# Hybrid RWKV-7 and attention layer on eight cores: weights of the next stage loaded into places of the stage before

## The edit

Attention's eight rows of w_in are loaded by SyncE, once the last RWKV projection is done, into eight buffers that take the place of the RWKV weights (w_in_bf). After the border they are only scaled; the tables EB and EBm then go to the same place. The zeroing of ones64, kmeta and kz moves from VectorE to GpSimd, ahead of the w_out loads, and TensorE waits for it only at its first scores. The FFN tiles are laid out so that the w_up blocks wu0 to wu5 lie on tables 0 and 1, and wu6 to wu15 on w_at_bf, uTc, sqb, qf, rs and utc. GpSimd loads the first six blocks during attention from the third chunk (50) on, one transfer of 8 per step (five steps a chunk), and the ten others from chunk 63 on, 8 transfers per step, after each step's work. The last six blocks and w_down are loaded after the second border as before.

```diff
@@ @@
     es_c = contextlib.ExitStack()
     sb = alloc(es_c)
+    eall = sb("eall", [128, 9216])
+    wsc = [eall[:, i * NAB * 128:(i + 1) * NAB * 128] for i in range(8)]
+    EB = [eall[:, i:i + 2048].rearrange("p (g c) -> p g c", g=2) for i in (0, 2048, 6144)]
+    EBm = [eall[0:16, i:i + 1024].rearrange("p (g c) -> p g c", g=2) for i in (4096, 5120, 8192)]
     w_at = sb("w_at_bf", [128, 8, NAB * 128], BF16)
+    uTc = sb("uTc", [128, 8, 512], BF16)
+    sqb = [sb("sqb%d" % i, [128, 512]) for i in range(2)]
+    qf = [sb("qf%d" % i, [128, 512]) for i in range(3)]
+    rs = [sb("rs%d" % i, [128, 512]) for i in range(3)]
+    utc = [sb("utc%d" % i, [128, D], BF16) for i in range(2)]
     w_out = sb("w_out_bf", [128, 8, D], BF16)
...
-    wsc = [xrc[i][:, 0:NAB * 128] for i in range(2)]
...
     es_b = contextlib.ExitStack()
     sb = alloc(es_b)
-    wu = [sb("wu%d" % i, [128, 8, 256], BF16) for i in range(NFC)]
+
+    u2T = [sb("u2T%d" % i, [128, 8, 514], BF16) for i in range(2)]
+
+    hal = [sb("hal%d" % i, [128, 88]) for i in range(2)]
+    st2_all = sb("st2", [128, 8])
+    st2 = [st2_all[:, 4 * i:4 * i + 4] for i in range(2)]
+    cb = sb("cb", [128, 56])
+
+    wu = [sb("wu%d" % i, [128, 8, 256], BF16) for i in range(6)]
+    nw = sb("nw", [128, D])
+    hb = [sb("hb%d" % i, [128, D]) for i in range(2)]
+
+    wu += [sb("wu%d" % i, [128, 8, 256], BF16) for i in range(6, NFC)]
...
@@ rwkv_sp @@
             load(xi)
+        q.wait_ge(*p_pj[PROJ_SEQ[-1]])
+        for dk in range(8):
+            ld_wa.done(e.dma_start(out=wsc[dk], in_=w_in_d[dk * 128:(dk + 1) * 128, NRB * 128:(NRB + NAB) * 128]), dk if dk < 7 else "end")
         pass_end(e, q, "sp", 0)
@@ @@
+    EARLY_WU, LATE_WU = 6, 10
+
+    def fetch_wu(e, q, count, blocks):
+
+        for n in range(q.fetched, min(q.fetched + count, 8 * blocks)):
+            fc, dk = n // 8, n % 8
+            ins = e.dma_start(out=wu[fc][:, dk, :], in_=w_up_d[fc, dk * 128:(dk + 1) * 128, :])
+            ld_wu[fc // 3].done(ins, "end" if dk == 7 and (fc % 3 == 2 or fc == NFC - 1) else (fc, dk))
+            q.fetched = n + 1
@@ attn_pe @@
-        q.wait_ge(*set_c["end"])
         q.wait_ge(*wc_act[6])
         q.wait_ge(*wc_dve[7])
...
                 if k == 0:
+                    q.wait_ge(*set_c["end"])
@@ attn_act @@
         for dk in range(0, 8, 2):
-            ins = e.activation(out=w_at[:, dk, :], in_=wsc[0], func=AF.Copy, scale=pc[:, N1 + dk:N1 + dk + 1])
-            wc_act.done(ins._wait_ge(*ld_wa[0][dk]), dk)
+            ins = e.activation(out=w_at[:, dk, :], in_=wsc[dk], func=AF.Copy, scale=pc[:, N1 + dk:N1 + dk + 1])
+            wc_act.done(ins._wait_ge(*ld_wa["end"]), dk)
@@ attn_dve @@
-        e.memset(ones64[:, :], 1.0)
-        e.memset(kmeta[:, :, :, :], 0.0)
-        for i in range(3):
-            for g in range(2):
-                for hf in range(2):
-                    ins = e.memset(kz[i][g][hf][:, :], 0.0)
-        set_c.done(ins, "end")
         for dk in range(1, 8, 2):
-            ins = e.tensor_scalar(out=w_at[:, dk, :], in0=wsc[1], scalar1=pc[:, N1 + dk:N1 + dk + 1], scalar2=None, op0=ALU.mult)
-            wc_dve.done(ins._wait_ge(*ld_wa[1][dk]), dk)
+            ins = e.tensor_scalar(out=w_at[:, dk, :], in0=wsc[dk], scalar1=pc[:, N1 + dk:N1 + dk + 1], scalar2=None, op0=ALU.mult)
+            wc_dve.done(ins._wait_ge(*ld_wa["end"]), dk)
@@ attn_pool @@
+        e.memset(ones64[:, :], 1.0)
+        e.memset(kmeta[:, :, :, :], 0.0)
+        for i in range(3):
+            for g in range(2):
+                for hf in range(2):
+                    ins = e.memset(kz[i][g][hf][:, :], 0.0)
+        set_c.done(ins, "end")
         q.wait_ge(*set_c["end"])
         for dk in range(8):
             ld_wo.done(e.dma_start(out=w_out[:, dk, :], in_=w_out_d[dk * 128:(dk + 1) * 128, :]), dk if dk < 7 else "end")
...
             if ch is not None and k in (1, 2):
                 weigh(ch, k - 1)
+            if ch == CSB[-1][0] and k == 0:
+                q.wait_ge(*p_v[NT - 1, c_n(NT - 1) - 1])
+                q.wait_ge(*qk[NT - 1, 5])
+            if ch is None and prev is None:
+                continue
+            if ch is None or ch >= CSB[-1][0]:
+                fetch_wu(e, q, 8, EARLY_WU + LATE_WU)
+            elif ch >= HALO_CH + 2:
+                q.wait_ge(*sc_p[HALO_CH + 1, 1, 1])
+                q.wait_ge(*sc_m[HALO_CH + 1, 1])
+                fetch_wu(e, q, 1, EARLY_WU)
@@ attn_sp @@
-        load(0)
+        for xi in range(3):
+            load(xi)
         ld_gd.done(e.dma_start(out=grd[:, :], in_=grd_d[:, :]))
-        for dk in range(8):
-            if dk >= 2:
-                q.wait_ge(*(wc_dve if dk % 2 else wc_act)[dk - 2])
-            ld_wa[dk % 2].done(e.dma_start(out=wsc[dk % 2], in_=w_in_d[dk * 128:(dk + 1) * 128, NRB * 128:(NRB + NAB) * 128]), dk)
-            if dk < 5:
-                load(dk + 1)
+        for xi in range(3, 6):
+            load(xi)
+        q.wait_ge(*wc_act[6])
+        q.wait_ge(*wc_dve[7])
         for v in range(3):
             table(v)
@@ ffn_pool @@
-        for fc in range(NFC):
-            for dk in range(8):
-                ins = e.dma_start(out=wu[fc][:, dk, :], in_=w_up_d[fc, dk * 128:(dk + 1) * 128, :])
-                ld_wu[fc // 3].done(ins, "end" if dk == 7 and (fc % 3 == 2 or fc == NFC - 1) else (fc, dk))
+        fetch_wu(e, q, 8 * NFC, NFC)
```

More of the change, by code:

```diff
@@ L68, in __init__ @@
         self.seen = {}
+        self.fetched = 0
     def wait_ge(self, sem, value):
@@ L257, in build_program @@
     xrc = [sb("xrc%d" % i, [128, D]) for i in range(3)]
-    utc = [sb("utc%d" % i, [128, D], BF16) for i in range(2)]
     stc = sb("stc", [128, 16])
[L260 to L263, removed]
     qn = [sb("qn%d" % p, [128, 4, 512], BF16) for p in range(2)]
@@ L271, in build_program @@
     rden = sb("rden", [128, 512])
-    EB = [sb("EB%d" % v, [128, 2, 1024]) for v in range(3)]
-    EBm = [sb("EBm%d" % v, [16, 2, 512]) for v in range(3)]
     grd = sb("grd", [128, 392])
     gst = sb("gst", [128, 160])
-    wsc = [xrc[i][:, 0:NAB * 128] for i in range(2)]
     print("[mem] attention pass free bytes/partition:", nc.sbuf_bytes_remaining)
@@ L283, in build_program @@
     sb = alloc(es_b)
-    wu = [sb("wu%d" % i, [128, 8, 256], BF16) for i in range(NFC)]
+    u2T = [sb("u2T%d" % i, [128, 8, 514], BF16) for i in range(2)]
[7 more added lines that the diff above has]
+    wu += [sb("wu%d" % i, [128, 8, 256], BF16) for i in range(6, NFC)]
     w_dn = sb("w_dn_bf", [128, NFC, D], BF16)
     cw = sb("cw", [128, 44 * 3])
-    cb = sb("cb", [128, 44])
-    u2T = [sb("u2T%d" % i, [128, 8, 514], BF16) for i in range(2)]
-    nw = sb("nw", [128, D])
     actT = sb("actT", [128, NFC, 512], BF16)
-    hb = [sb("hb%d" % i, [128, D]) for i in range(2)]
     hd = [sb("hd%d" % i, [128, D]) for i in range(2)]
     u2tok = [sb("u2tok%d" % i, [128, D], BF16) for i in range(2)]
-    hal = [sb("hal%d" % i, [128, 88]) for i in range(2)]
-    st2 = [sb("st2_%d" % i, [128, 4]) for i in range(2)]
     cA = [sb("cA%d" % i, [128, 512]) for i in range(2)]
@@ L1103, in build_program @@
     NT = len(CSB)
-    ld_wa = [dsig("ld_wa%d" % i) for i in range(2)]
+    ld_wa = dsig("ld_wa")
     ld_wo = dsig("ld_wo")
@@ L1109, in build_program @@
     ld_gd = dsig("ld_gd")
-    set_c, g_wb, g_mx, g_sh = on("dve_guard", 4)
+    set_c, = on("pool_setc", 1)
+    g_wb, g_mx, g_sh = on("dve_guard", 3)
     g_sk, = on("act_guard", 1)
@@ L1754, in ffn_sp @@
         ld_cf.done(e.dma_start(out=cw[:, :], in_=cw_d[:, :]), "cw")
-        ld_cf.done(e.dma_start(out=cb[:, :], in_=cb_d[:, :]), "end")
+        ld_cf.done(e.dma_start(out=cb[:, 0:44], in_=cb_d[:, :]), "end")
         for i, (kind, ci) in enumerate(H_ORDER):
```

## What the kernel has to compute

```python
def rwkv7_step(S, inp):
    r, w, k, v, a, b = inp
    sa = jnp.einsum('bhij,bhj->bhi', S, a)
    S = S * w[:, :, None, :] + sa[..., None] * b[:, :, None, :] + v[..., None] * k[:, :, None, :]
    y = jnp.einsum('bhij,bhj->bhi', S, r)
    return S, y

# swa_mixer (8 query heads, 2 key heads of 64; window 128; 16 meta keys; T5 bias; sinks)
    q = rms_norm(q.reshape(B, L, ATTN_Q_HEADS, ATTN_HEAD_DIM), q_norm_w)
    k = rms_norm(k.reshape(B, L, ATTN_KV_HEADS, ATTN_HEAD_DIM), k_norm_w)
...
    s = jnp.concatenate([s_meta, s_band], axis=-1).astype(jnp.float32) * scale + bias.astype(jnp.float32)
    s = jnp.where(mask_all, s, MASK_VALUE)
    m = jnp.maximum(jnp.max(s, axis=-1, keepdims=True), sink)
    e = jnp.exp(s - m)
    prob = (e / (jnp.sum(e, axis=-1, keepdims=True) + jnp.exp(sink - m))).astype(v.dtype)
    o = (jnp.einsum('bhgnqm,bmhd->bnqhgd', prob[..., :N_META], meta_v)
         + jnp.einsum('bhgnqk,bnkhd->bnqhgd', prob[..., N_META:], vband))

def conv_ffn(u, w_up, conv_w, conv_b, w_down):
    hid = u @ w_up
    hid = (hid * conv_w[0] + shift_right(hid, 1) * conv_w[1]
           + shift_right(hid, 2) * conv_w[2] + conv_b)
    gate, val = jnp.split(hid, 2, axis=-1)
    return (jax.nn.silu(gate) * val) @ w_down

def reference(x, ...):      # x (2, 8192, 1024), float32
...
        u = rms_norm(h, norm1_w[layer])
        p = u @ w_in[layer]
        y_rwkv = rwkv7_mixer(p[..., :RWKV_IN], ...)
        y_attn = swa_mixer(p[..., RWKV_IN:], ...)
        h = h + jnp.concatenate([y_rwkv, y_attn], axis=-1) @ w_out[layer]
        u = rms_norm(h, norm2_w[layer])
        h = h + conv_ffn(u, w_up[layer], conv_w[layer], conv_b[layer], w_down[layer])
    return h[:, N_META:]
```

## Where the time went without the edit

| | us |
| --- | --- |
| median of 3 runs | 3041.9 |
| lowest and highest run | 3039.77 and 3082.57 |
| the profiled execution's own time | 3032.8 |
| its slowest core's span (core 2) | 3031.3 |
| spans of the 8 cores | 3003.7 to 3031.3 |

### Its profile

How to read it: one execution, slowest core, us unless ns; L and a number is a source line. 1 busy time by engine, 2 the same in 40 slices (tenths; PEclk the granted TensorE clock), 3 DMA queues, 4 the chain that set the end, 5 groups by cost and what they waited for, 6 DMA issues and landing times.

```text
span 3031.3 us, 85756 instructions; the slowest of 8 cores (3003.7 to 3031.3 us)
## 1 busy us (share of the span) xinstructions
PE 2148.3 (71%) x35553; PEld 1320.4 (44%) x35684; DVE 1710.5 (56%) x2840; ACT 1717.1 (57%) x3460; POOL 715.5 (24%) x1166
## 2 busy tenths in 40 slices
PE   2577777777777777766666666626788566979797
PEld 1355545554555556544444444413334233434343
DVE  2666556655666556565666665622333267586774
ACT  3667767766777767666655665425554244344331
POOL 0322212221222213121122111002222391121121
PEclk9778887788777777877787787758899789989999
DMA  5000010000100000000000000060110394201101
GB/s 147 29 30 3 30 30 31 17 16 30 30 30 3 30 30 10 17 16 16 16 16 16 16 2 2 2 199 14 42 56 35 80 172 92 70 20 65 35 35 42
DMA packets 57018, 119.34 MB, mean 39 GB/s; under 512 B 7008, under 2 KB 30560, under 8 KB 56640
## 3 DMA queue, kind: packets, MB, share of 16 engines
q1 hardware_dynamic: 26112, 93.96, 9.3%
q0 software_dynamic: 30528, 19.90, 5.0%
HBM read 116.42 MB, written 17.30 MB: 44 GB/s over the span
## 4 chain that ended last, share of the span: by engine, by line
PE 38%; DVE 24%; ACT 21%; issue 12%; DMA 3%; POOL 1%; SPq 0%; DVEq 0%; ACTq 0%; POOLq 0%
PE pb L501 11%; PE pcq L534 6%; PE pcq L1602 4%; ACT utok L718 2%; PE pb L1233 2%; PE pcq L1224 2%; DVE TT L939 2%; PE pb L1184 2%; DVE NL L928 2%; PE pb L1602 2%; DVE At L912 2%; PE pbf L552 1%; DVE t L901 1%; ACT NL L791 1%; DVE t L914 1%
## 5 line engine op out<-in xcount | busy, mean ns | idle before, releaser
L501 PE MATMUL pb<-uT,w_in_bf 128*128 128x256 bf16 (+2 forms) x1815 | 349.0, 353 | 58.2 <-ACT lwbuf L729 38.3
L501 PEld LDWEIGHTS pb<-uT,w_in_bf 128*128 128x128 bf16 x1872 | 190.8, 109 | 199.3 <-issue 99.6
L738 ACT ACTIVATE tmp<-pb,pc 128x256 f32<-128x256 f32 (+2 forms) x234 | 131.8, 567 | 254.7 <-PE pb L501 253.8
L939 DVE TENSOR_TENSOR TT<-pcq,TT 128x512 bf16<-128x512 f32 x325 | 209.5, 682 | 92.8 <-PE pcq L534 92.3
L534 PE MATMUL pcq<-NL 64*64 64x64 bf16 x9360 | 223.5, 206 | 42.9 <-DVE S L967 23.8
L534 PEld LDWEIGHTS pcq<-NL 64*64 64x64 bf16 x9360 | 199.1, 121 | 107.3 <-issue 102.2
L1034 POOL COPY carry<-tmp 128x1 f32<-128x1 f32 x234 | 43.5, 186 | 846.3 <-ACT tmp L738 845.8
L1594 PE MATMUL pcq<-u2T,wu 128*128 128x512 bf16 x914 | 217.1, 387 | 18.2 <-DVE hal L1697 12.5
L534 PE MATMUL pcq<-TT,NL 64*64 64x64 bf16 x5200 | 151.7, 207 | 83.6 <-ACT NL L791 44.8
L791 ACT ACTIVATE NL<-pcq 128x512 bf16<-128x512 f32 x325 | 190.1, 597 | 8.1 <-PE pcq L534 7.3
L534 PEld LDWEIGHTS pcq<-TT,NL 64*64 64x64 bf16 x5200 | 128.6, 122 | 117.5 <-issue 105.4
(11 more groups left out here) (248 smaller groups left out, 5345.1 us busy)
## 6 DMA issues: line engine op xcount, KB each, us to landing
xb<-xl SPq DMA_DIRECT2D x65, 512.0 KB, 3.8
hb<-hmid SPq DMA_DIRECT2D x33, 512.0 KB, 3.6
wu<-w_up POOLq DMA_DIRECT2D x176, 64.0 KB, 6.9
xbc<-xl SPq DMA_DIRECT2D x18, 512.0 KB, 6.5
hmid<-xrc SPq DMA_DIRECT2D x17, 512.0 KB, 2.8
out<-hb SPq DMA_DIRECT2D x16, 512.0 KB, 2.7
w_dn_bf<-w_down POOLq DMA_DIRECT2D x22, 256.0 KB, 17.9
kbuf<-w_in SPq DMA_DIRECT2D x4, 896.0 KB, 6.1
```

The costliest lines, as they stand in the source:

```text
L501: ins = e.matmul(b[:, 0:W], w_in[:, dk, cc * 128:(cc + 1) * 128], uT[:, dk, 0:W], start=(dk == 0), stop=(dk == 7))
L738: ins = e.activation(out=tmp[z % 2][:, 1:W + 1], in_=ringP["pj", t, cc][:, 0:W], func=AF.Copy, scale=pc[:, MU + cc:MU + cc + 1])
L939: ins = e.tensor_tensor(out=TT[x][n][:, :, :], in0=two(ringC["T", ch, lev]), in1=TT[x][o][:, :, :], op=ALU.add)
```

## On the chip

Change in run time: -0.51%.

| | before | after |
| --- | --- | --- |
| median, us | 3041.86 | 3035.87 |
| lowest, highest run | 3035.53, 3100.09 | 3016.85, 3079.44 |
| the profiled execution's own time | 3032.8 | 3025.47 |
| its slowest core's span | 3031.3 (core 2) | 3023.6 (core 7) |

The ratio of after to before is 0.9949, with a 95% interval from 0.9925 to 0.9974: 3041.9 x 0.9949 = 3026 us, 16 us less than before. The medians hold runs in which the cores of one die ran longer at a lower granted clock, and the ratio leaves out the longest of them but keeps five of the changed kernel (3036 to 3051 us, granted clock 0.79 to 0.81 on a die), without which its median is 3022 us, so the gain of 16 us is if anything too small.

The account below looks back on a forecast made before the run. The first border was taken to wait for attention's weight rows, the second for its hidden-state chain, with VectorE and ScalarE setting the pace after 2443. Sum: 3041.9 - 29 - 1 + 2 + 1 = 3015 us, range 3003 to 3030.

Parts of the forecast that it names:

- The first border: From RWKV pass to attention: weight rows loaded before the border bring the first token square from 2013.39 to about 1984, 29 us gained.
- the rest: Left at the first border: four scalings of 1.04 us, three token chunks and guard table (7 us plus latency), guard chain 3 us.
- The 80 late issues: Last two attention chunks: loading 80 pieces costs GpSimd 0.53 us each, 42 us, but it can run ahead: 2 us lost.
- strongest way to a slower time: Attention: GpSimd's issues delay meta weighting 2 us in each of 15 chunks, 20 more in the last two: 3065 us.
- The second border: 2402 to 2443: hidden-state load, square, norm, next load end it, not w_up; loads stay as crowded, gain about 1 us.
- The clock: Whole kernel: a busier TensorE may be granted a little less clock, 1 us lost.

## Review

### Why the prediction was right, and where its sum was off

**What was forecast and what came.** The forecast was 3015 us, 27 us less than before, with a range from 3003 to 3030. The ratio of 0.9949 makes it about 3026 us, 16 us less, inside the range and on the side forecast. The kernel got faster because attention's weight rows are in place when attention begins (30 us less at the first border), and by only 16 us because 80 weight transfers issued by GpSimd at the end of attention cost 13 us. The total is off by 11 us, and nearly all of that is this one term.

**The first border: right.** The forecast gave 29 us for loading attention's eight weight rows during the RWKV pass. Measured on all cores, the time from the end of that pass to attention's first token square fell from 40.6 to 10.6 us, by 30.0. With this part alone the kernel took 0.9900 of before (0.9884 to 0.9916), some 30 us less. The forecast named the rest rightly too: the guard table, landing behind three token chunks, is what ScalarE last waits for (7.77 us).

**The 80 late issues: the term of the sum that was mis-sized.** The forecast put 2 us on loading ten w_up blocks in the last two attention chunks, with the reason that GpSimd can run ahead of the others. They cost 13 us (the time from the last score matmul to the first hidden-state load, 37.6 us with them and 24.4 without), nearly half of what the first border gave. Without them the kernel took 0.9899 of before (0.9876 to 0.9922), with them 0.9949 (0.9925 to 0.9974); with the first border put back and the w_up loads in attention kept, it took 1.0074 (1.0033 to 1.0115), longer than before. There are two parts:

- 7.4 us in the last chunks. The price of an issue was right (0.53 us: 32 of them took 16.95 us), and so was the idea of running ahead, but only up to a point. GpSimd's program is in order, and the weighing of chunk 64's first meta scores stands behind 32 issues. Before, it waited 10.5 us for those scores; that slack is all that it can run ahead by. 17 us of issues did not fit in it, and 8 more issues, 4.3 us, stand before the second weighing. The second weighings of the two chunks moved from 14.0 to 23.4 us apart, and the output projection, which follows the weighted values, ended 7.4 us later. The forecast had named this delay as its strongest way to a slower time, with 30 us over the earlier chunks and 20 in the last two: over the earlier ones nothing was lost (367.8 us to the last score matmul, before 368.0).
- 5.5 us at the border. All engines wait there for GpSimd's drain, which ended 8.56 us after its last issue; before, it ended 0.73 us after GpSimd's last instruction, long before the last store opened the border. The forecast had no term for this. The drain's length follows the number of transfers issued since the drain before, not how near they lie: 0.58 us with 6, 0.73 with 8, 4.65 with 56, 5.79 with 70, and 8.40 to 8.56 with 136 to 198, the same on nearly every core. With only the six early blocks loaded in attention it took 4.65 us, but it ended some 15 us before the last store landed and cost nothing. After the change it costs time because GpSimd was also late: its last issue ended 0.7 us behind the last matmul, and the drain 4.1 to 4.7 us after the last store had landed.

With each late transfer cut to a quarter of its bytes, both parts stayed (37.8 us from the last score to the first hidden-state load, against 37.6; the same 16.96 and 9.33 us). So it is not traffic, and not landing either, for the last transfer had landed some 5 us before the drain ended. The Trainium skill, "DMA: Bandwidth & Descriptors", section "SWDGE vs HWDGE vs iDMA", says that for transfers issued from GpSimd a core of that engine computes the descriptors in software. By that rule an issue takes GpSimd's own time, and the trace agrees; that this time does not follow the bytes is what the runs show, with 0.53 us per issue at 64 columns and at 256, 128 rows in both.

**The second border: right.** The forecast gave about 1 us to having w_up early, because the chain there is hidden-state load, square, norm, next load, and not w_up. It measured 36.2 us after and 35.2 before: no gain. With the weight issues held back until the first five chunks were normalised it fell to 24.7 us, since the three loads on the chain took 12.2 us together instead of 23.7. Taking 16 of 22 blocks out of the crowd did not help, for the six others and w_down still fill the 36 us in which the loads run (DMA share 1.13). The Trainium skill, "DMA: Bandwidth & Descriptors", section "Queues, rings and completion order", says that each DMA engine takes turns between its queues a packet at a time. By that rule a load shares the engines with whatever is queued beside it, however much is queued behind that; the traces agree: the three loads took 7.1, 7.6 and 9.1 us with 48 w_up transfers left, 6.9, 7.3 and 8.5 with 128, and 7.3, 7.8 and 9.2 with all 176 (the first border changed alone).

**The clock: nothing.** The forecast added 1 us for a lower granted clock of a busier TensorE; no stage shows it. Attention from the first token square to the last score took 367.8 us against 368.0, and the FFN from the first up-projection to the last down-projection 582.4 against 583.3.

**What the profiles alone would have misled on.** In the two profiled executions the RWKV pass ended 8.8 us later after the change (1973.7 against 1964.9, means of the cores), which looks like a price of loading weights at its end. It is not: the last projection, which comes before that load, was already 8 us later (1881.1 against 1873.0). With the load taken out again the pass ended at 1972.3, and from the last projection to the end of the pass it took 91.9 us before, 92.6 after and 92.0 with the load taken out. The profiled execution of before, 3032.8 us, was shorter than each of its 21 timed runs (3035.5 and up), so it is that profile which is short. What sets such differences between executions of the same instructions stays open.

### What to carry to other kernels

A load moved into an earlier stage is paid for by the engine that issues it: count issues x time of one against the idle time ahead of that engine's next needed instruction, and not against its idle time over the stage. One issue a step cost nothing here and eight a step cost 13 us. Where that engine may be the last to reach a barrier, add its drain, which here grew with every transfer issued since the barrier before, to 8.6 us. And before taking bytes away from a crowded border, look at which transfer its chain waits for: putting that one first made the way to the first up-projection 11.5 us shorter, where removing 16 of 22 other blocks gave none.

### What the runs showed of the hardware

- A transfer of 128 rows issued by GpSimd took it 0.53 us (16.95 us for 32) with 64 columns as with 256.
- GpSimd's drain took the longer the more transfers it had issued since the drain before, from the end of its last instruction: 0.58 us with 6, 0.73 with 8, 4.65 with 56 (the last of them some 80 us back), 5.79 with 70, 8.56 with 136, 8.40 with 150 and with 198. Up to 70 that is 0.08 us for each; a quarter of the bytes changed nothing (8.56 us). Why it stops growing is open.
- A 512 KB load by SyncE took 3.3 to 5.5 us with no weight transfer beside it, and 7.1 to 9.1 us beside GpSimd's weight transfers (means of the cores, three loads each).
- GpSimd zeroed 128x512 bf16 in 0.63 us (7.56 us for 12), VectorE in 0.54 (6.43 for 12).
